# The last down projection in products of 256 columns, its last output chunk ended by token halves

**Profile.** How to read it: one execution, slowest core, us unless ns; L and a number is a source line. 1 busy time by engine, 2 the same in 40 slices (tenths; PEclk the granted TensorE clock), 3 DMA queues, 4 the chain that set the end, 5 groups by cost and what they waited for, 6 DMA issues and landing times.

```text
span 1748.3 us, 21957 instructions
## 1 busy us (share of the span) xinstructions
PE 1723.8 (99%) x7845; PEld 1393.1 (80%) x7845; DVE 1136.2 (65%) x1428; ACT 679.8 (39%) x919; POOL 393.1 (22%) x169
## 2 busy tenths in 40 slices
PE   9999999999999999999999999999999999999998
PEld 6888788888887876878888888888657788888886
DVE  7566777776656886677777676563765677777222
ACT  4123444444333335444444422432563544444221
POOL 2444100000544330210000055444202200000442
PEclk9999999999999999999999999999999999999999
DMA  5233232233664220132222366332201232222232
GB/s 196 97 108 98 91 99 96 98 96 112 226 216 145 97 85 1 61 108 96 96 96 96 122 218 213 137 107 85 72 1 49 77 103 96 96 96 96 97 109 72
DMA packets 52188, 186.34 MB, mean 107 GB/s; under 512 B 5920, under 2 KB 6048, under 8 KB 52128
## 3 DMA queue, kind: packets, MB, share of 16 engines
q1 hardware_dynamic: 51552, 184.34, 31.6%
q10 hardware_dynamic: 576, 1.20, 0.2%
HBM read 183.41 MB, written 2.10 MB: 106 GB/s over the span
## 4 chain that ended last, share of the span: by engine, by line
PE 91%; DVE 5%; ACT 3%; issue 1%; POOL 0%; DMA 0%; DVEq 0%; ACTq 0%; SPq 0%
PE ps L1528 27%; PE ps L1530 27%; PE ps L1529 27%; PE ps L1828 1%; PE ps L1798 1%; PE ps L1713 1%; PE ps L1715 1%; PE ps L1714 1%; DVE RAB L1105 1%; PE ps L1805 1%; DVE acc L907 1%; PE ps L1817 1%; PE ps L1573 0%; PE ps L1939 0%; PE ps L1587 0%
## 5 line engine op out<-in xcount | busy, mean ns | idle before, releaser
L509 POOL TENSOR_TENSOR WL<-raw,WH 128x1024 fp32r<-128x1024 f32 x156 | 382.0, 2449 | 1320.6 <-ACT WH L554 1320.6
L1528 PE MATMUL ps<-XH,WH 128*128 128x512 f32 x1480 | 579.4, 392 | 1.9 <-POOL XL L516 0.9
L1530 PE MATMUL ps<-XH,WL 128*128 128x512 f32 x1480 | 576.0, 389 | 0.0
L1529 PE MATMUL ps<-XL,WH 128*128 128x512 f32 x1480 | 575.9, 389 | 0.0
L554 ACT ACTIVATE WH<-raw 128x1024 fp32r<-128x1024 f32 x291 | 308.4, 1060 | 571.9 <-PE ps L1530 534.0
L1528 PEld LDWEIGHTS ps<-XH,WH 128*128 128x128 f32 x1480 | 277.9, 188 | 63.8 <-issue 2.5
L1530 PEld LDWEIGHTS ps<-XH,WL 128*128 128x128 f32 x1480 | 277.8, 188 | 58.2
L1529 PEld LDWEIGHTS ps<-XL,WH 128*128 128x128 f32 x1480 | 277.9, 188 | 58.0 <-issue 1.0
L1528 PE MATMUL ps<-HH,WH 128*128 128x512 f32 x528 | 205.5, 389 | 0.0
L1529 PE MATMUL ps<-HL,WH 128*128 128x512 f32 x528 | 205.4, 389 | 0.0
L1530 PE MATMUL ps<-HH,WL 128*128 128x512 f32 x528 | 205.4, 389 | 0.0
(11 more groups left out here) (280 smaller groups left out, 1958.0 us busy)
## 6 DMA issues: line engine op xcount, KB each, us to landing
raw<-w_tiles SPq DMA_DIRECT2D x291, 512.0 KB, 3.3
ada<-ada_tiles SPq DMA_DIRECT2D x32, 512.0 KB, 5.6
trig<-ada_tiles SPq DMA_DIRECT2D x16, 512.0 KB, 6.9
X<-x_in SPq DMA_DIRECT2D x4, 512.0 KB, 6.3
out_x<-X SPq DMA_DIRECT2D x8, 256.0 KB, 2.0
RAB<-c_in SPq DMA_DIRECT2D x2, 512.0 KB, 4.6
MK<-mask_in ACTq DMA_DIRECT2D x1, 640.0 KB, 3.8
trig<-rope_in SPq DMA_DIRECT2D x2, 256.0 KB, 2.9
```

The source lines that it names most:

```text
L509: nc.gpsimd.tensor_tensor(WL[k % SPL][:, :], raw[:, k, :], f32(WH[k % SPL][:, :]), ALU.subtract).then_inc(s_lo, 1)
L1528: mm(bank, h, xh, start=first, stop=False)
L1529: mm(bank, h, xl, start=False, stop=False)
L1530: return mm(bank, lo, xh, start=False, stop=last)
```

**Timings so far.**

| | us |
|---|---|
| median of 3 runs (1749.15 to 1750.81) | 1749.61 |
| span of the profiled execution | 1748.3 |
| PE busy | 1723.8 (99%) |
| PEld busy | 1393.1 (80%) |
| DVE busy | 1136.2 (65%) |
| ACT busy | 679.8 (39%) |
| PE's share of the chain that ended last | 91% |

**Reference program.**

```python
        up = _causal_dwconv(h @ w_up[l], conv_w[l], conv_b[l])
        gate, val = jnp.split(up, 2, axis=-1)
        x = x + (1.0 + gate2) * ((jax.nn.silu(gate) * val) @ w_down[l])
    return _rmsnorm(x, g_final)     # w_down: 2816 x 1024, x: 512 x 1024
```

**Patch.** The last down projection is written out without a loop, and each product of 512 columns becomes two of 256 columns, one for each half of the tokens, with the same weights. In the last output chunk the second half of the tokens goes to bank 7, and for the last 6 of its 22 blocks all products of the first token half come before those of the second. DVE adds the last chunk to X in two halves, ACT squares it in two halves, and TensorE sums each half of the squares as it comes, with 3 `awake` products in between where there were 5.

```diff
+            def down_halves(f, phase):
+                half = S // 2
+                for m in range(KD):
+                    M = M0[phase] + m
+                    banks = (ps[M % 4], ps[7] if m == KD - 1 else ps[M % 4])
+                    bank_free(M)
+                    for j in range(3):
+                        t = T0[phase] + 3 * m + j
+                        tile_ready(t)
+                        n = min(BLK, FF - BLK * j)
+                        pe.wait_ge(s_hl, FF * f + BLK * j + n)
+                        def part(b, w, x, q, first, last):
+                            cols = slice(q * half, (q + 1) * half)
+                            return mm(banks[q][:, cols], w[t % SPL][:, b * P:(b + 1) * P], x[:, BLK * j + b, cols],
+                                      start=first, stop=last, skip_group_check=True)
+                        if m == KD - 1 and j == 2:
+                            for q in range(2):
+                                for b in range(n):
+                                    part(b, WH, HH, q, False, False)
+                                    part(b, WH, HL, q, False, False)
+                                    last = part(b, WL, HH, q, False, b == n - 1)
+                                if q == 0:
+                                    last.then_inc(s_lefthalf, 1)
+                        else:
+                            for b in range(n):
+                                end = j == 2 and b == n - 1
+                                for w, x in ((WH, HH), (WH, HL), (WL, HH)):
+                                    for q in range(2):
+                                        last = part(b, w, x, q, j == 0 and b == 0 and w is WH and x is HH and (q == 0 or m == KD - 1),
+                                                    end and w is WL)
+                        last.then_inc(s_pe, 1)
...
-            down(2, "DN2")
+            down_halves(2, "DN2")
             pe.wait_ge(s_acc, ACC0[N_END + 1])
             token_squares(acc, 0, ps[5], s_early)
-            awake(5)
+            pe.wait_ge(s_leftsq, 1)
+            for n in range(2):
+                mm(ps[4][:, n:n + 1], SQ[:, 1, n * P:(n + 1) * P], cc("ones")[:, 0:1], start=True, stop=True)
+            awake(3)
             pe.wait_ge(s_sq, SQ0[N_END + 1])
-            token_squares(SQ[:, 1, :], 0)
+            for n in range(2, 4):
+                last = mm(ps[4][:, n:n + 1], SQ[:, 1, n * P:(n + 1) * P], cc("ones")[:, 0:1], start=True, stop=True)
+            last.then_inc(s_ssum, 1)
```

```diff
+            def halved(M, g):                                        # VectorE
+                half = S // 2
+                dve.wait_ge(s_lefthalf, 1)
+                v.scalar_tensor_tensor(X[:, KD - 1, 0:half], ps[M % 4][:, 0:half], g, X[:, KD - 1, 0:half],
+                                       ALU.mult, ALU.add).then_inc(s_leftx, 1)
+                product(M)
+                v.scalar_tensor_tensor(X[:, KD - 1, half:S], ps[7][:, half:S], g, X[:, KD - 1, half:S],
+                                       ALU.mult, ALU.add).then_inc(s_ev, 1)
...
+                        if n == N_END and late:                      # ScalarE, in residual
+                            half = S // 2
+                            ahead(T0[phase] + (k + 1) * tiles_per_m - 1, i, per)
+                            act.wait_ge(s_leftx, 1)
+                            nc.scalar.activation(SQ[:, k % 2, 0:half], X[:, m, 0:half], ACT.Square).then_inc(s_leftsq, 1)
+                            act.wait_ge(s_ev, m + (M0[phase] + 1))
+                            nc.scalar.activation(SQ[:, k % 2, half:S], X[:, m, half:S], ACT.Square).then_inc(s_sq, 1)
+                            continue
```

More of the change, by code:

```diff
@@ L322, in build @@
         s_fin = sem("s_fin")
+        s_lefthalf = sem("s_lefthalf")
+        s_leftx = sem("s_leftx")
+        s_leftsq = sem("s_leftsq")
         s_out = sem("s_out")
@@ L957, in body @@
                             last()
+                        if n == N_END and m == KD - 1:
+                            halved(M0[phase] + m, gm[:, gate, m:m + 1])
+                            early_sums(n)
+                            continue
                         product(M, i, per)
```

**Forecast.** The prediction took TensorE to bound the kernel in the last down projection. From 1749.6 us it added 7.0 us for the narrower products and took off 0.6 us at the end: 1756.0 us, between 1747.5 and 1758.5.

**Effect.** About level: a run takes 0.35% more time than it did.

The kernel after the change takes 1755.92 us (median of 7 runs, 1754.75 to 1757.70), the kernel before, run beside it, 1749.86 us (7 runs, 1749.15 to 1750.81). The ratio is 1.0035 with a 95% interval of 1.0025 to 1.0046, so the change costs about 6.1 us, between 4.4 and 8.0.

What follows compares the result with a forecast made beforehand.

Steps and rivals of the forecast that it cites:

- TensorE bounds the stage, so its pace is the time: Last down projection: products follow each other without a gap, 0.2267 us each, so the 528 take 119.7 us.
- The 0.0133 us left over beside 512 columns is fixed for a product and does not go with the columns: 7.0 us more: Last down projection: each 256-column product takes 0.1067 + 0.0133 = 0.120 us, the 1056 products 126.7 us, 7.0 us more.
- the other (about 1748.5 us): Last down projection: 0.0133 us goes with columns or is hidden, 0.112 to 0.1135 us per product; chance of same 0.33.
- the load: Last down projection: each product's weight load, named as one possible owner of the 0.0133 us left over per product.
- Loads need not stretch the stage to twice its length: Last down projection: 1056 loads with their products need at least 118.3 us; a float32r load in so short a product unmeasured.
- The bound of 0.112 us for a load with its product: Floor read from the attention: a run of 8 is 0.67 us longer than a run of 2, 0.112 us each.
- The end gains 0.6 us: Behind the last product: shorter add and square, 4 instead of 8 one-column products, TensorE itself busy; 0.6 us saved.
- The sum of 1756.0 us: Whole kernel, likeliest case: 1749.6 + 7.0 - 0.6 = 1756.0 us, slower.
- the chances: Whole kernel: faster 0.07, same 0.33, slower 0.60.

**Why the prediction was right.**

The main cause: each float32r product in the last down projection takes its columns at 2.4 GHz plus 0.0133 us, and the change doubles their number in a stage where TensorE has no gap. Products of 512 columns took 0.2267 us and 528 of them 119.78 us; products of 256 columns took 0.120 us and 1056 of them 126.71 us. With only the narrow products put into the old kernel the loss was 6.8 us by the clock and 6.93 us in the trace; with wide products put back in seven of the eight chunks, it was gone (ratio 1.0002, interval 0.9992 to 1.0011).

Point by point:

- *TensorE bounds the stage, so its pace is the time.* Right. The number of products times the distance of two starts gives the stage, before (528 x 0.2267 = 119.7 us of 119.78) and after (1056 x 0.120 = 126.7 us of 126.71), so there are no gaps, and the whole 6.93 us show up in the distance from the first product to the first sums.
- *The 0.0133 us left over beside 512 columns is fixed for a product and does not go with the columns: 7.0 us more.* Right: 6.93 us. The prediction could not tell the two cases apart from the rows before: it kept the other (about 1748.5 us) inside its range and gave 0.33 to no change, so the choice was a bet and not a reading. Products of 512 columns alone leave it open; the second size settles it. With half of the weight columns in each product, and half of the output left out, the pace fell to 0.1134 us, which leaves 0.0067 us beside the columns. So the load was a good suspect; that it is the load and not the number of output rows is not shown.
- *Loads need not stretch the stage to twice its length.* Right: it grew from 119.78 to 126.71 us. A load's recorded length is 192 ns, longer than the distance of two products, 120 ns, but the loads overlap. The bound of 0.112 us for a load with its product, taken from plain float32 products of 128 columns, was not reached.
- *The end gains 0.6 us.* Nearly: 0.53 us to the add of the sums (2.88 us before, 2.35 after), about 0.45 us in the span. The add and the square became shorter by 0.27 and 0.21 us, and four one-column products stand behind the squares instead of eight. As the prediction said, TensorE itself is then the later one: in the trace after the change the squares wait from 1744.99 to 1745.43 us for it, 0.44 us, where before the change it waited for them. So the shorter add and square brought only 0.14 us (the last sums start to load 1.58 us after the first sums start, 1.72 before) and the four products fewer 0.39 us (from that load to the add 0.77 us, 1.16 before). How much fewer awake products would give back was not tried.
- *The sum of 1756.0 us.* The median is 1755.92 us. The forecast difference is 6.4 us, the measured one 6.1 (4.4 to 8.0): slower clear of noise, though by 0.35% only, and the chances name no size that parts slower from same. Some of the closeness of the sum is chance: the kernel before came out 0.25 us above the 1749.61 us that the sum starts from, and on single executions the span ahead of the stage alone differs by about 2 us between the traces.

The Trainium skill, page "TensorE: Matmul & The Clock Gate", section "Back-to-back issue gap", gives 518 cycles for an isolated product of 512 columns and 262 for 256, so almost nothing fixed; an estimate from this page for the stage would be 528 x 6 cycles, 1.3 us more. The rows here show 0.2267 and 0.120 us, at 2.4 GHz 544 and 288 cycles, and the measurement decides. The section "Step-by-step: what each phase is for" of the same page of the Trainium skill says that loading the next weights takes no read bandwidth from the running matmul. The bfloat16 awake products here, whose results nobody reads, agree (0.160 us for 384 columns). The float32r products have a surplus, which halves with the weight columns. Whether it is lost at a read port, against that statement, or elsewhere, no run here shows.

**What to carry to other kernels.**

Before a matmul is cut into narrower ones, take its pace from the distance of starts in the trace and subtract the columns at the granted clock: what is left may be paid again for every new product. One width cannot tell; here a second one did, and 0.0133 us, 6% of a 512-column float32r product, was 11% of a 256-column one. Cut only where something waits for the part, and count there too: the gain here was about 0.5 us behind the last product and used one chunk of eight in halves, which by the trace cost 0.87 us itself, while the other seven only paid (6.1 of the 6.9 us). Within that chunk only 18 of the 66 products cut in two are from the 6 blocks that are ordered by token halves; whether the others could have stayed wide was not tried. And when the consumer behind the last product gets shorter, look at who is late next; here it was TensorE's own side work.

**What the runs showed of the hardware.**

- A float32r product with its own load of 128 weight columns took 0.2267 us for 512 columns and 0.120 us for 256: columns at 2.4 GHz plus 0.0133 us. With 64 weight columns and 256 columns it took 0.1134 us, plus 0.0067 us. bfloat16 products of 384 columns with 128 weight columns took 0.160 us, with nothing added.
- The weight load's row was busy without a gap at the pace of 0.120 us (20.00 of 20 us), with loads of 192 ns; at 64 weight columns it was so too, with loads of 134 ns at a faster pace, 0.1134 us. With 512 columns the row had gaps (16.54 of 20 us) and the surplus was the same 0.0133 us. So a full row of loads did not tell what set the pace.
- The trace after the change has as many loads as products (1056), also where two products that follow each other have the same weights. Whether the second load can be left out was not tried.
